# Expert products in plain 32 bits over four column quarters of TensorE, 96 rows an item, in a kernel of two transformer blocks

## What was changed

Expert weights stay in 32 bits and are used as they landed: no rounding, no splitting. The three weight rings (`w_raw`, `w_hi`, `w_lo`) together make one ring of 12 raw chunks. TensorE's 128 columns are used as four quarters of 32: the stationary operand is 32 token rows, and each quarter has its own moving columns and its own 32 PSUM partitions. An item has 96 rows, that is three groups of 32; three quarters each take one group with weight columns 0 to 383, the fourth takes columns 384 to 511 for all three groups in three short products. Overflow items (now up to five) begin at over 96 rows. The gates are applied as results are added up. SyncE waits on `expert_used`, which TensorE counts up itself.

```diff
@@
-RAW_MORE = 2
+GROUP = 32
+ROWS = (96,) * N_EXP
+OVER_ROWS = 96
+MAX_OVER = 5
+ITEMS = N_EXP + MAX_OVER
-MOE_DOWN = [4] * 6 + [2, 2]
+MOE_DOWN_CHUNKS = KE // 4
+MOE_CHUNKS = MOE_UP_CHUNKS + 2 * MOE_DOWN_CHUNKS
+EXPERT_RING = 3 * RING
+def quarter(rows, g):
+
+    if rows == 96:
+        return [(g, 0, 384, 0)] if g < 3 else [(t, 384, P, t * P) for t in range(3)]
+    return [(g % 2, 256 * (g // 2), 256, 0)]
@@ memory
+        (expert_w,) = layout(at_w, ("expert_w", [P, EXPERT_RING, CHUNK], F32))
@@ sync, loads of an item
-                        elif k < RING:
-                            sp.wait_ge(S("lo_ready"), N_BEFORE_MOE + k + 1)
...
+                        if i == 0 and k < EXPERT_RING:
+                            c = N_BEFORE_MOE - RING + k // 3
+                            sp.wait_ge(S("w_used" if k % 3 else "lo_ready"), RING + c + 1)
...
+                            sp.wait_ge(S("expert_used"), used(i, k - EXPERT_RING + 1))
@@ scalar, in an item
-                copy(w_hi[:, (N_BEFORE_MOE + k) % RING, 0:item_width(k)], raw(slot, item_width(k))).then_inc(S("hi_ready"), 1)
...
+                    copy(mg[:, 0:w_], psum[:, 2 * (j % 2), 0:w_], ACT.Silu).then_inc(S("mg_ready"), 1)
@@ vector, in an item
-                    TT(w_lo[:, at, 0:n], raw(slot, n), w_hi[:, at, 0:n].bitcast(F32), ALU.subtract).then_inc(S("lo_ready"), 1)
-                TT(mh_lo[:, 4 * j:4 * j + 4, :], psum[:, 6 + j % 2, :].rearrange("p (k n) -> p k n", n=P),
-                   mh_hi[:, 4 * j:4 * j + 4, :].bitcast(F32), ALU.subtract).then_inc(S("mh_split"), 1)
@@ tensor, one chunk of an item
-                    for kk in range(nk):
-                        wh, wl = (w[:, slot, kk * NB:(kk + 1) * NB] for w in (w_hi, w_lo))
-                        q = k0 + kk
-                        mm(o, hi[:, q, :], wh, start=(q == first), stop=False)
-                        mm(o, hi[:, q, :], wl, start=False, stop=False)
-                        m = mm(o, lo[:, q, :], wh, start=False, stop=(q == last))
-                    m.then_inc(S("w_used"), 1)
+                    pe.wait_ge(S(f"expert_landed{s_ // 2}"), landed)
+                    for kk in range(4):
+                        w = expert_w[:, expert_buffer(s_), kk * NB:(kk + 1) * NB]
+                        for g in range(4):
+                            for n, (t, c0, nc_, o0) in enumerate(quarter(rows, g)):
+                                m = mm(psum[GROUP * g:GROUP * (g + 1), bank, o0:o0 + nc_], of(q0 + kk, t), w[:, c0:c0 + nc_],
+                                       start=(q0 + kk == 0 and n == 0), stop=(q0 + kk == last), skip_group_check=True)
+                            if kk == 3:
+                                m.then_inc(S("expert_used"), 1)
@@ tensor, end of the item of the last expert
+                if i >= STORED:
+                    scatter(i, 0)
+                    scatter(i, 1)
```

More of the change, by code:

```diff
@@ L110, with rows_of, item_columns, turned_place @@
 MOE_PAIRS = D_EXP // NB
-MOE_DOWN = [4] * 6 + [2, 2]
 MOE_UP_CHUNKS = MOE_PAIRS * 4
-MOE_CHUNKS = MOE_UP_CHUNKS + 2 * len(MOE_DOWN)
+MOE_DOWN_CHUNKS = KE // 4
+MOE_CHUNKS = MOE_UP_CHUNKS + 2 * MOE_DOWN_CHUNKS
+EXPERT_RING = 3 * RING
 STORED = N_EXP - 1
+FIRST_ROW = [sum(ROWS[:i]) for i in range(N_EXP)]
+ZERO_ROW = FIRST_ROW[STORED]
+def rows_of(i):
+    return ROWS[i] if i < N_EXP else OVER_ROWS
+def item_columns(rows):
+    return 384 if rows == 96 else 256
+def quarter(rows, g):
+    if rows == 96:
+        return [(g, 0, 384, 0)] if g < 3 else [(t, 384, P, t * P) for t in range(3)]
+    return [(g % 2, 256 * (g // 2), 256, 0)]
+def turned_place(rows, f, t):
+    if rows == 96:
+        return (f, GROUP * t) if f < 3 else (t, 96)
+    return f % 2, 64 * (f // 2) + GROUP * t
 def build(nc, a, out, upto="end"):
@@ L325, in build, with expert_slot, expert_buffer, used @@
         N_BEFORE_MOE = chunk0.get("moe", N_STATIC)
[L326 to L361, removed]
+        def expert_slot(i, k):
+            at = MOE_CHUNKS * i + k if i < N_EXP else k
+            s_ = at % EXPERT_RING
+            if i < N_EXP:
+                uses = at // EXPERT_RING + 1
+            else:
+                before = len(range(s_, MOE_CHUNKS * N_EXP, EXPERT_RING))
+                uses = before + (i - N_EXP) * len(range(s_, MOE_CHUNKS, EXPERT_RING)) + k // EXPERT_RING + 1
+            return s_, 32 * uses
+        def expert_buffer(s_):
+            return RING * (s_ % 3) + (N_BEFORE_MOE + s_ // 3) % RING
+        def used(i, k):
+            return 4 * (MOE_CHUNKS * i + k)
+        def stored_by(i):
+            return 32 + sum(48 if rows_of(q) == 96 else 32 for q in range(i))
         block = ctx.enter_context(nc.Block())
@@ L442, in expert @@
                 def expert(i, e):
[L444 to L449, removed]
-                        elif k < RING:
-                            sp.wait_ge(S("lo_ready"), N_BEFORE_MOE + k + 1)
-                        else:
[L453 to L457, removed]
+                    chunks = [(moe_up, k0, n0) for j in range(MOE_PAIRS) for n0 in (j * NB, D_EXP + j * NB) for k0 in (0, 4)]
@@ new lines, in expert @@
+                    chunks += [(moe_down, 4 * q, n0) for n0 in (0, NB) for q in range(MOE_DOWN_CHUNKS)]
+                    for k, (m, k0, n0) in enumerate(chunks):
+                        s_, _ = expert_slot(i, k)
+                        if i == 0 and k < EXPERT_RING:
+                            c = N_BEFORE_MOE - RING + k // 3
+                            sp.wait_ge(S("w_used" if k % 3 else "lo_ready"), RING + c + 1)
+                        elif i > N_EXP and k < EXPERT_RING:
+                            sp.wait_ge(S("expert_used"), used(i, 0))
+                        else:
+                            sp.wait_ge(S("expert_used"), used(i, k - EXPERT_RING + 1))
+                        sp.dma_start(expert_w[:, expert_buffer(s_), :].rearrange("p (k n) -> p k n", n=NB),
+                                     m[e, k0 * P:(k0 + 4) * P, n0:n0 + NB].rearrange("(k p) n -> p k n", p=P)
+                                     if isinstance(e, int) else
+                                     m[bass.ds(e, 1), k0 * P:(k0 + 4) * P, n0:n0 + NB].rearrange("e (k p) n -> p (e k) n", p=P))\
+                          .then_inc(S(f"expert_landed{s_ // 2}"), 16)
@@ L1123, in _ @@
                 root_tile(1)
[L1126 to L1130, removed]
-                    copy(w_hi[:, (N_BEFORE_MOE + k) % RING, 0:item_width(k)], raw(slot, item_width(k))).then_inc(S("hi_ready"), 1)
-            def item(i):
-                item_head(i)
-                item_end(i)
@@ L1186, in last_end @@
-            def last_end():
-                c0 = chunk0["ple1"]
-                round_to(c0 + 2, n_items * R_ITEM)
-                wait_used(act, N_BEFORE_MOE, n_items * R_ITEM)
-                item_rows(ITEMS, 1)
-                round_to(c0 + 4, n_items * R_ITEM)
+                        turned_part(j - 1)
+                    if j == 2 and i >= STORED:
+                        act.wait_ge(S("sel_turned"), i - STORED + 1)
+                        if rows == 96:
+                            copy(selt[0:96, 0, :], psum[0:96, 4, 0:SEQ])
+                            for u in range(3):
+                                c_ = (u % 2) * SEQ
+                                copy(selt[96:P, 1 + u, :], psum[96:P, 4 + u // 2, c_:c_ + SEQ])
+                        else:
+                            for q in range(2):
+                                copy(selt[64 * q:64 * (q + 1), q, :], psum[64 * q:64 * (q + 1), 4, 0:SEQ])
+                        act.drain().then_inc(S("selt_ready"), 1)
@@ new lines, in item @@
+                turned_part(MOE_PAIRS - 1)
+                act.wait_ge(S("xr_turned"), i + 1)
+                copy(xg[:].rearrange("p (b k) n -> p b (k n)", b=2), psum[:, 2:4, 0:384]).then_inc(S("xg_ready"), 1)
+                if 0 < i <= STORED:
+                    act.wait_ge(S("zero_stored"), stored_by(i))
+                for n in range(2):
+                    act.wait_ge(S("expert_used"), used(i, MOE_UP_CHUNKS + (n + 1) * MOE_DOWN_CHUNKS))
+                    to = ys if i < STORED else ys_hi
+                    copy(to[:, n, 0:w_], psum[:, 4 + n, 0:w_]).then_inc(S("ys_hi_ready"), 1)
@@ L1882, in added @@
                 for t in tiles:
-                    i = TT(y[:, t, cols], y[:, t, cols], psum[:, 4 + 2 * t + h, :], ALU.add)
+                    i = STT(y[:, t, cols], psum[:, 4 + 2 * t + h, :], gates_of[:, 4 + t:5 + t], y[:, t, cols], ALU.mult, ALU.add)
                 return i
-            def scattered(n):
-                for h in range(2):
-                    added(n, h).then_inc(S("y_added"), 1)
             def add_last(t):
@@ L1896, in add_last, with item @@
                 dve.bn_stats(bn[:, t, 1, :], y[:, t, NB:D])
-            def item(i, first=False):
-                item_head(i, first)
-                item_end(i)
-            def item_head(i, first=False):
-                c0, r = N_BEFORE_MOE, i * R_ITEM
```

(181 more changed lines are left out.)

318 lines of the change are left out of this document (101 added, 217 removed).

## The program it belongs to

```python
SEQ, D_MODEL, N_EXPERTS, TOP_K, D_FF_EXPERT = 256, 1024, 8, 2, 3584

def swiglu(x, w_gate_up, w_down):
    g, u = jnp.split(x @ w_gate_up, 2, axis=-1)
    return (jax.nn.silu(g) * u) @ w_down

def moe_swiglu(x, router_w, router_b, w_gate_up, w_down):
    xf = x.reshape(-1, D)
    logits = jnp.einsum('td,de->te', xf, router_w, preferred_element_type=F32) + router_b.astype(F32)
    top_v, top_i = lax.top_k(logits, TOP_K)
    gates = jax.nn.softmax(top_v, axis=-1)
    combine = jnp.sum(gates[..., None] * jax.nn.one_hot(top_i, N_EXPERTS, dtype=F32), axis=1)
    y = jnp.zeros(xf.shape, F32)
    for e in range(N_EXPERTS):
        y = y + combine[:, e:e + 1] * swiglu(xf, w_gate_up[e], w_down[e]).astype(F32)
    return y
```

## The kernel as it stood

| | before |
|---|---|
| device time, median of 3 runs | 1798.7 us (1798.28 to 1798.76) |
| span of the profiled execution | 1796.4 us |
| PE busy | 1766.9 us (98%) |
| PEld busy | 1482.2 us (83%) |
| DVE busy | 1377.1 us (77%) |
| ACT busy | 1101.7 us (61%) |
| chain that ended last | PE 90%, DVE 6% |
| DMA moved | 496.93 MB, mean 277 GB/s |
| three expert products of gate and up, L2901 to L2903 | x892 each, 356.5, 352.5, 352.3 us |
| the same lines on the down product | x448 each, 178.4, 177.0, 176.9 us |
| expert splits, L1866 | x236 at 2188 ns, x116 at 2195 ns |

### One profiled run, no edit

The page is one execution under the profiler, slowest core; times in us unless marked ns, Lnnn a source line. Parts: engine busy times, 40 slices in busy tenths (PEclk is TensorE's granted clock), DMA queues, the critical chain, the costliest instruction groups (busy, mean ns, idle before and its releaser), DMA issues.

```text
span 1796.4 us, 23383 instructions
## 1 busy us (share of the span) xinstructions
PE 1766.9 (98%) x9479; PEld 1482.2 (83%) x9483; DVE 1377.1 (77%) x1227; ACT 1101.7 (61%) x982; POOL 75.1 (4%) x95
## 2 busy tenths in 40 slices
PE   8999999999999999999999999999999999999997
PEld 6979998887999877778788888888888888888886
DVE  4877884478555475789888888888888888988986
ACT  5556563564444255376677776767776767677663
POOL 2200000300000001000000000000000000000100
PEclk8999999999999999999999999999999999999999
DMA  7435556432654552289999999999999999999991
GB/s 263 165 136 198 194 166 241 154 130 105 217 183 165 206 197 95 71 329 373 341 399 357 365 397 349 378 381 345 397 377 344 399 357 366 389 342 394 402 346 53
DMA packets 250481, 496.93 MB, mean 277 GB/s; under 512 B 10630, under 2 KB 15818, under 8 KB 250368
## 3 DMA queue, kind: packets, MB, share of 16 engines
q1 hardware_dynamic: 244992, 477.30, 73.0%
q0 software_dynamic: 4944, 16.50, 2.5%
q10 hardware_dynamic: 432, 1.57, 0.2%
HBM read 489.56 MB, written 5.78 MB: 276 GB/s over the span
## 4 chain that ended last, share of the span: by engine, by line
PE 90%; DVE 6%; issue 1%; ACT 1%; DVEq 1%; DMA 0%; ACTq 0%; SPq 0%
PE psum L2901 17%; PE psum L2903 17%; PE psum L2902 17%; PE psum L2287 6%; PE psum L2290 5%; PE psum L2289 5%; PE psum L2153 5%; PE psum L2155 5%; PE psum L2154 5%; PE psum L2310 3%; DVE w_lo L1866 1%; PE psum L2184 1%; DVE w_lo L1245 1%; DMA w_raw<-in_w_in 0%; DVE x L1357 0%
## 5 line engine op out<-in xcount | busy, mean ns | idle before, releaser
L662 ACT ACTIVATE w_hi<-w_raw 128x2048 fp32r<-128x2048 f32 (+1 forms) x357 | 642.4, 1835 | 96.6 <-PE psum L2155 57.6
L1866 DVE TENSOR_TENSOR w_lo<-w_raw,w_hi 128x2048 fp32r<-128x2048 f32 (+1 forms) x236 | 507.0, 2188 | 72.6 <-ACT w_hi L662 72.4
L2901 PE MATMUL psum<-w_hi,xg_hi 128*128 128x512 f32 x892 | 356.5, 400 | 1.1 <-DVE w_lo L1866 1.1
L2903 PE MATMUL psum<-w_hi,xg_lo 128*128 128x512 f32 x892 | 352.5, 395 | 0.0
L2902 PE MATMUL psum<-w_lo,xg_hi 128*128 128x512 f32 x892 | 352.3, 395 | 0.0
L1245 DVE TENSOR_TENSOR w_lo<-w_raw,w_hi 128x2048 fp32r<-128x2048 f32 (+3 forms) x119 | 262.3, 2230 | 111.9 <-ACT w_hi L662 109.8
L1866 DVE TENSOR_TENSOR w_lo<-raw_more,w_hi 128x2048 fp32r<-128x2048 f32 (+1 forms) x116 | 250.1, 2195 | 35.5 <-ACT w_hi L662 35.3
L2287 PE MATMUL psum<-xt_hi,w_hi 128*128 128x256 f32 (+2 forms) x880 | 249.1, 283 | 0.7 <-DVE w_lo L1245 0.7
L2290 PE MATMUL psum<-xt_hi,w_lo 128*128 128x256 f32 (+2 forms) x880 | 248.0, 282 | 0.0
L2289 PE MATMUL psum<-xt_lo,w_hi 128*128 128x256 f32 (+2 forms) x880 | 248.0, 282 | 0.0
L662 ACT ACTIVATE w_hi<-raw_more 128x2048 fp32r<-128x2048 f32 (+1 forms) x118 | 210.5, 1824 | 16.1 <-PE psum L2903 12.6
(11 more groups left out here) (446 smaller groups left out, 2097.1 us busy)
## 6 DMA issues: line engine op xcount, KB each, us to landing
w_raw<-in_moe_w_gate_up SPq DMA_DIRECT2D x150, 1024.0 KB, 8.7
raw_more<-in_moe_w_gate_up SPq DMA_DIRECT2D x74, 1024.0 KB, 8.5
w_raw<-in_moe_w_down SPq DMA_DIRECT2D x64, 1024.0 KB, 7.5
raw_more<-in_moe_w_down SPq DMA_DIRECT2D x32, 1024.0 KB, 7.3
w_raw<-in_w_up SPq DMA_DIRECT2D x22, 1024.0 KB, 5.4
w_raw<-in_ffn_w_gate_up SPq DMA_DIRECT2D x22, 1024.0 KB, 5.6
w_raw<-in_w_in SPq DMA_DIRECT2D x12, 1024.0 KB, 5.5
w_raw<-in_ab_w_in SPq DMA_DIRECT2D x12, 1024.0 KB, 5.4
```

Source lines behind the costliest of these rows:

```text
L662: return act.activation(o, i, func, **kw)
L1866: TT(w_lo[:, at, 0:n], raw(slot, n), w_hi[:, at, 0:n].bitcast(F32), ALU.subtract).then_inc(S("lo_ready"), 1)
L2901: mm(o, hi[:, q, :], wh, start=(q == first), stop=False)
L2903: m = mm(o, lo[:, q, :], wh, start=False, stop=(q == last))
```

## A guess before measuring

The prediction took memory at 400 GB/s, just above TensorE, to bound the expert items: 8 items x 8 us = 64 us and 7 us at the opening, off 1799, gave 1728 us, range 1690 to 1795.

## Timing with the edit

Run time went down by 2.1%.

The changed kernel takes 1759.2 us (median of 4 runs, 1757.4 to 1761.1) against 1798.5 us before; the ratio is 0.9785 with a 95% interval of 0.9771 to 0.9799, so it is 39 us faster.

A forecast was written before the change was run, and what follows sets the result against it.

The forecast's parts named there:

- Splitting does not set the pace inside an item: In the experts, ScalarE and VectorE do not set an item's pace, so removing rounding and splitting buys only the opening.
- An item took 120 us before: In the experts before the change, 168 blocks at about 0.69 us for three products each, 120 us an item.
- The opening gives 7 us: At the experts' opening the chain stands on three splits (4.99 us) and one more (2.30 us), about 7 us, all gone.
- Four quarters run side by side: On TensorE, the four quarters of a weight block overlap, so a block takes 0.64 us and 168 blocks 108 us.
- 384 columns in 0.64 us: On TensorE, a quarter streams 384 columns of full 32-bit product at 1.7 ns a column, 0.64 us.
- No extra for the short form, 111 us an item: Short 32-bit products cost no extra per column on TensorE; 108 us of blocks with turns make about 111 us an item.
- At 400 GB/s memory needs 112 us an item: In the experts, DMA moves 44 MB and about 1 MB of rows an item at 400 GB/s, 112 us.
- Memory takes over as the limit: In the experts, memory bounds items just above TensorE, saving 8 us in each of 8 items, 64 us.
- The sum: Whole kernel: 1799 - 64 - 7 = 1728 us, with no gain or loss at the end.
- The ways to the slower side: Quarters overlap imperfectly: 0.80 us a block, 137 us an item, kernel 1928 us; or over 96 tokens: some 112 us. Slower: 0.24.

The follow-up runs named there:

- thin splits: The kernel before the change, with rounding and splitting of each expert chunk cut from 2048 columns to 64: 1794.5 us against 1797.4, ratio 0.9984.

## Afterwards

### Why the prediction was right in its direction and too large in its size

The prediction was 1728 us in a range of 1690 to 1795; the kernel took 1759.2, 39 us less than before where 71 were expected. The main cause of the gain is the shorter time of a block of weights on TensorE. Over 64 unbroken blocks, three rounded products of 512 columns took 0.697 us a block, and the plain 32-bit product over four quarters takes 0.657: 168 x 0.04 = 6.7 us an item, of which 6.1 show (121.7 to 115.6 us an item). Not all of it is shown to come from the form: with three full-width products put back in the changed kernel, over stand-in operands, an item took 117.9 us and the kernel 1771.2. So 2.3 us an item go with the form of the product, and the other 3.8 were gone with the stand-in operands too, for a reason that stays open (it is not the splitting: see the first step below). The ring of 12 is what let TensorE's pace show: memory alone asks for 117.5 us an item, and with 6 chunks in the ring the same products gave 1780.5 us in place of 1759.2. About half of the 39 us so hangs on the ring.

- **"Splitting does not set the pace inside an item."** Right. With rounding and splitting cut to 64 columns in the kernel before, an item stayed at 121.7 us and the kernel gained 3 us (1794.5 against 1797.4).
- **"An item took 120 us before."** Too low: the milestones give 121.7, since a block took 0.697 us and not 0.69. This alone would have made the gain larger, not smaller.
- **"The opening gives 7 us."** Mis-sized. The prediction read the price from the pieces of VectorE on the chain, 4.99 and 2.30 us. TensorE was busy for 11.4 of those 12.5 us, since it had chunks to work on meanwhile. The thin splits gained 3.5 us by the first milestone. The change gave an estimated 1.7 us of this back in 4 us at a granted clock of 0.57, so that the net is about 1 us: of the 6.1 us gained up to the first milestone, some 4.7 are the shorter item.
- **"Four quarters run side by side."** Right in kind. One after another, four 32-bit products of 384 columns would take 4 x 0.66 = 2.6 us by the pace seen in the earlier attention (1536 columns in 2.63 us); they take 0.657. The Trainium skill, "TensorEngine Tiling (Array Packing)", Key Properties, says that tiles operate independently and in parallel; the trace agrees with 0.657 us for the four.
- **"384 columns in 0.64 us."** The prediction's own rows give more: 1.7 ns a column is 0.65 us, and over a longer stretch of the same products 0.66. Measured were 0.657 a block, 168 x 0.657 = 110.4 us an item in place of 108.
- **"No extra for the short form, 111 us an item."** Mis-sized. The form costs: with one long product in the fourth quarter a block fell to 0.647 us. So do the breaks: three turns of hidden rows take 0.48 us among the quarters and 0.33 us among full-width products, eight turns of token rows 0.81 and 0.66 us, and each restart adds about 0.1 us. The turns of an item take 4.4 us where 3 were allowed. TensorE alone needs 115.6 us an item, with half of the loads left out. The Trainium skill, in the same section of "TensorEngine Tiling (Array Packing)", says that a change of the tiling mode drains TensorE; the 0.15 us, the same for three turns and for eight, agree, though no run isolates the drain.
- **"At 400 GB/s memory needs 112 us an item."** This is the step that failed most. The 392 to 406 GB/s were windows of 8 us in a kernel that moved 371 on average. With half of the products left out the changed kernel's loads moved 385 GB/s at a share of 1.05, 117.5 us an item; with all products and a ring of 6 an item took 118.6. Memory is the slower of the two by 2 us or more and not by 1. The kernel before did move 400 GB/s for 80 us late in the experts, but under the changed kernel's loads no run came near it for so long, so a rate read in one kernel did not carry over to the other; why is open. The Trainium skill, "DMA: Bandwidth & Descriptors", Specifications, states about 358 GB/s as HBM's limit for a core, as half of what two cores share; here one core ran, and it moved 381 to 385 for over 500 us, so the measurement decides.
- **"Memory takes over as the limit", from the first item on.** Wrong in time. The ring was filled before the experts began, so TensorE set the pace up to the sixth milestone, and memory only in the last items (118.2 and 124.0 us), where it cost 9.1 us of the span. The two sides are so near that a store of 12 chunks carries the difference for most of the stage.
- **The sum.** 8 us an item were expected where five items gave 6.2 each, one 3.6, and the last lost 1.7; up to the first milestone, item and opening together gave 6.1 us, with 7 expected from the opening alone. No loss at the end was expected, and 1.8 us were lost: behind the last milestone 74.6 us against 72.9. With half of the loads left out it is 74.4, so memory is hardly the cause, which stays open. That is why 71 us became 39.
- **The ways to the slower side** did not come: the fourth quarter's short pieces cost 0.010 us a block where the slower side would have taken 0.16, and no expert had more than 96 tokens.

### What to carry to other kernels

When two engines are both near their limits, get the pace of each alone from a run in which the other has half of its work; a burst seen in one trace need not be a rate that a whole stage of another kernel can have. If the two paces differ by a few per cent and the slower one is memory, with idle time ahead of the stage, a deeper ring filled in that time may hide most of the difference, and its worth is seen with the ring cut back. Splitting work that fills VectorE for 103 us of 120 was worth 3 us of the whole, since TensorE hardly ever waited for it: look at the busy share of the engine that sets the end, also where the chain names another.

### What the runs showed of the hardware that was not expected

- Four 32-bit products in four column quarters overlap almost fully: 64 blocks of 4 x 384 columns in 42.06 us, 0.657 us a block, which is about what 384 columns alone take in the earlier attention (0.66 us).
- The granted clock falls where TensorE waits often: with half of the products left out it was 0.85 to 0.87 on average for hundreds of us, with waits of up to 4.7 us. It was also 0.57 for 4 us at the opening of the changed kernel, right behind a wait of 0.9 us, and 1.00 in the kernel before, without that wait. But with half of the products left out it was 1.00 there behind the same wait, so the wait alone is not the cause, which stays open.
- The rate of the DMA depended on something beside the share of its engines. In the changed kernel, windows of 4 us before the experts:

```profile
758.00:762.00 4.00, 2.58 (x16) 1.50 (x15) 3.65 (x7) 1.28 (x4) 0.80 (x2) 1.00 1.05 387
766.00:770.00 4.00, 3.71 (x21) 2.02 (x20) 3.26 (x16) 0.00 (x0) 0.21 (x1) 1.00 1.03 413
```

Between 1020 and 1140 us the kernel before had windows of 8 us at up to 406 GB/s, with chunks of 1 MB landing some 8 us after their issue; the changed kernel moved 380 with 13.7 us. Fewer loads in flight do not explain it: with three full-width products put back, chunks landed after about 7 us and the rate was still 380, and with the ring of 6, landing in 10 us, it was 379. The cause stays open; the place of the buffers and the order of the loads were not tried.
- Three products of 512 columns took 0.681 us a block over stand-in operands and 0.697 over the real ones, with the splitting gone or cut to a thirty-second. Why is open.
